# A hybrid decoder trunk on eight cores: weight loads spread over a stage, rotary transfers reordered, two normalizations moved

## The chip, the cores and the metric

The kernel runs on one Trainium2 chip, on 8 of its cores. Each core takes two of the sixteen sequences and does the whole layer for them; the cores exchange nothing. The metric is the device time of the slowest core in microseconds (us). The engines are TensorE (PE in the profile, PEld for its weight loads), VectorE (DVE), ScalarE (ACT), GpSimd (POOL) and SyncE (SP). Two of them issue DMAs here: SP (queue q1) and POOL (queue q0); only POOL's convert float32 in memory to bfloat16 on chip.

## The reference, cut to what matters

```python
h = rmsnorm(x, norm_in_g)
cq, ckv, kr, gate_mla, gq, gk, gv, gk_low, gate_gla, merge_a, merge_b = split_in(h @ w_in)
# MLA: 8 heads, 64 + 32 rotary dimensions, causal softmax over 2048 positions
q = rmsnorm(cq) @ w_uq;  kv = rmsnorm(ckv) @ w_ukv
o_mla = mla_attention(q_nope, rope(q_rope), k_nope, rope(kr), v)
y_a = (o_mla * silu(gate_mla)) @ w_mla_br
# GLA: 4 heads, chunked linear attention with decay
o_gla = rmsnorm(gla_chunked(gq, gk, gv, log_sigmoid(gk_low @ w_gk_up + b_gk) / 16))
y_b = (o_gla * silu(gate_gla)) @ w_gla_br
merged = sigmoid(merge_a) * y_a + sigmoid(merge_b) * y_b
x = x + merged @ w_out
x = x + sigmoid(rmsnorm(x) @ w_ple_gate) * rmsnorm(p @ w_ple)
return rmsnorm(x, final_norm_g)
```

x is (16, 2048, 1024) float32, p (16, 2048, 256).

## The kernel before, in words

**Three stages.** A core's 4096 tokens are worked through in three stages without a barrier between them: `pass_M` (normalization, low-rank projections, MLA attention; about the first 587 us of the span), `pass_G` (gates, GLA; to about 917 us) and `pass_P` (merge, output, per-layer embedding, final norm). Every engine runs its own program; they meet at semaphores, and the order on each engine is the order of the code.

**The MLA stage** has 8 blocks b of 512 tokens, four to a sequence. While the attention of block b runs in 16, 32, 48 or 64 steps (`steps`), TensorE fills in the projections of block b + 1, a few matmuls after each step. The fill is a list of units, `UNITS`: T0 to T3 (transposes of the normalized tiles), L0 to L2 and K0, K1 (low-rank projections), S0, S1 (sums of squares over the rank, from which ScalarE makes the root `rq`), R (rotary keys), Q0 to Q3, X0, X1 (rotary queries), N0 to N3 (keys), V0 to V3. Each engine has a function `after(b, u)` that does its part of a unit. Blocks 0 and 4 begin a sequence, so that their first step needs their own keys; the others need theirs later. The short attention blocks, with 16 steps, are 0 and 4, and in them blocks 1 and 5 are prepared. The projections alternate between banks 6 and 7 of PSUM, so that a late evacuation on DVE stops TensorE two units later.

DVE normalizes the four x tiles of the block after (`norm(b + 1, t)`, line 614) behind the units that `normed_beside` names: tiles 0 and 1 when S0's sum is there, tiles 2 and 3 when S1's is, before DVE scales `ckvn` (line 652) and copies the queries (line 676). SP loads the x tiles of two blocks ahead behind the units that `loaded_behind` names, after a wait for the normalization of the tile whose buffer it reuses.

SP's part of the rotary work: behind X1 it waits for POOL's rotated queries, writes both halves to DRAM (`rot<-qr`, line 463), waits for each half to have landed, reads it back with heads and dimensions changed over (`qT<-rot`, line 467), and then issues the eight loads of the next block's cosines and sines (`angles`, `cs<-tr`, line 436). Behind N3 it waits for the key copy on DVE, moves the odd heads (`kT<-kT`, line 454), waits for that, and spreads the rotary keys over the heads (`kT<-kr`, line 458). The first scores of a block (line 387) wait for `q_rope`, those with the block's own keys for `k_rope`.

**The GLA stage** has 8 units u of 512 tokens, in four windows t each. In unit u TensorE runs the projections of unit u (LG, V, Q, K, G, in the order of `WINDOWS`, line 841 and 839 for V, 830 for LG) beside the chunks of unit u - 1; M0 to M3 (line 822) are the MLA gates of the next unit. Three PSUM banks rotate through these. Beside it the MLA outputs are divided by their denominators: `load_pair(m)` on SP reloads one pair of heads (`hu<-raw`, lines 952 and 954) into one of two buffers, ScalarE takes Ln and Exp of the denominators (lines 1076, 1078), POOL multiplies twice (lines 986, 991), and `ua_done(m)` lets SP load pair m + 2. ScalarE does this between its evacuations of V (1035, 1047) and of the gates (1052, 1057). POOL's loop over n = 0 to 31 does the root of chunk n (lines 1011, 1013), and for the first two of each four also two pairs.

The six weights of the last stage are loaded by POOL at the start of this stage, one after the other without a wait: `wP` (4 MB on chip), `wo`, `wpg` (2 MB each), `wml`, `wgl_` (1 MB each), `wpl`. Their first reader is `early_merge` in the ninth round, at about 917 us. `wgate`, read by M0 to M3, is loaded by POOL at the start of the kernel, last of the first weights.

Of the kernel before, what the change touches and what calls it, by code (L numbers as in the profile page):

```python
# [36 lines left out]
def _program(known):  # L37
# [14 lines left out]
    w_mla = din("w_mla", [512, D])  # L52
    w_gla = din("w_gla", [512, D])
# [34 lines left out]
    with top:  # L88
# [55 lines left out]
        def pass_M(wreg, g_early):  # L144
# [8 lines left out]

            def normed_beside(b, u):

                return ((u[1],) if u[0] == "V" else ()) if b == 0 else {("S", 0): (0, 1), ("S", 1): (2, 3)}.get(u, ())

            def loaded_behind(b, u):

                return ((u[1],) if u[0] == "V" else ()) if b == 0 else {("Q", 0): (0, 1), ("Q", 1): (2, 3)}.get(u, ())  # L160

            PIECES = {"T": 8, "L": 8, "K": 8, "S": 3, "R": 8, "X": 3, "N": 2, "V": 2, "Q": 3}

# [48 lines left out]
            with contextlib.ExitStack() as st_:  # L212
# [212 lines left out]
                def sync(sp):  # L425
# [12 lines left out]
                    def after(b, u):  # L438
                        if b + 2 < 8:
                            for t in loaded_behind(b, u):  # L440
                                load(b + 2, t)
                        if u == ("T", 3):
                            sp.wait_ge(*hT_full.at(b, 3))
                            sp.dma_start(out=hu[b, :, 0:8, :], in_=hT[:]).then_inc(*h_out.mark(b, by=16))
                        elif u == ("Q", 3):
                            sp.wait_ge(*proj_cp.at(b, "Q", 3))
                            sp.dma_start(out=qT[b % 2][0:64, 1:8:2, :], in_=qT[b % 2][64:128, 0:8:2, :]).then_inc(*q_odd.mark(b, by=16))
                        elif u == ("X", 0):
                            sp.wait_ge(*kr_mul.at(b, 2))
                            sp.dma_start(out=gl[b], in_=kr[112:128, :]).then_inc(*g_out.mark(b, by=16))  # L450
                        elif u == ("N", 3):
                            cols = slice(slot(b) * 128, slot(b) * 128 + 512)
                            sp.wait_ge(*proj_cp.at(b, "N", 3))
                            sp.dma_start(out=kT[0:64, 1:8:2, cols], in_=kT[64:128, 0:8:2, cols]).then_inc(*k_odd.mark(b, by=16))
                            sp.wait_ge(*k_odd.at(b))
                            for r in range(2):
                                sp.wait_ge(*kr_rot.at(b, r))
                                sp.dma_start(out=kT[64 + 16 * r:80 + 16 * r, :, cols],
                                             in_=kr[32 * r:32 * r + 16, :].unsqueeze(1).broadcast_to([16, 8, 512])).then_inc(*k_rope.mark(b, by=16))
                        elif u == ("X", 1):  # L460
                            for r in range(2):
                                sp.wait_ge(*q_rot.at(b, r))
                                sp.dma_start(out=rot[b, r], in_=qr[:, r, :]).then_inc(*q_kept[r].mark(b, by=16))
                            sp.wait_ge(*q_odd.at(b))
                            for r in range(2):
                                sp.wait_ge(*q_kept[r].at(b))
                                sp.dma_start(out=qT[b % 2][64 + 16 * r:80 + 16 * r, :, :], in_=rot[b, r].rearrange("(h i) n -> i h n", h=8)).then_inc(*q_rope.mark(b, by=16))
                            if b + 1 < 8:
                                angles(b + 1)

# [23 lines left out]
                def gpsimd(pool):  # L494
# [38 lines left out]
                    pool.dma_start(out=wkr[:], in_=kchunks(w_kr)).then_inc(*w_at["wkr"].mark(0, by=16))  # L533
                    pool.dma_start(out=wkk[:], in_=kchunks(w_ukvk)).then_inc(*w_at["wkk"].mark(0, by=16))
                    pool.dma_start(out=wkv[:], in_=kchunks(w_ukvv)).then_inc(*w_at["wkv"].mark(0, by=16))
                    pool.dma_start(out=wgate[:], in_=wi[:, :, 672:1184]).then_inc(*wG_in[3].mark(0, by=16))
                    for u in FIRST:
                        after(0, u)
                    for b in range(8):
                        if b == 7:  # L540
                            pool.wait_ge(*proj_ps.at(7, "V", 3))
                            pool.dma_start(out=wG[:, :, 0:1024], in_=wi[:, :, 1184:2208]).then_inc(*wG_in[0].mark(0, by=16))
                            pool.dma_start(out=wG[:, :, 1024:1536], in_=wi[:, :, 2224:2736]).then_inc(*wG_in[1].mark(0, by=16))
                            pool.dma_start(out=wg17[0:17, :], in_=w_gk17).then_inc(*wG_in[2].mark(0, by=16))
                        units = ended(b)
                        for k, (i, j) in enumerate(steps(b)):
                            if i and j == 2:
                                pair_end(b, i - 1)
                            if b and (i, j) == (0, 2):
                                pair_end(b - 1, 3)  # L550
                            if b + 1 < 8:
                                for u in units[k]:
                                    after(b + 1, u)
# [55 lines left out]
                def vector(dve):  # L609
# [20 lines left out]
                    def after(b, u):  # L630
# [38 lines left out]
                        elif kind == "V":  # L669
                            dve.tensor_copy(out=V[:, slot(b, c), :, 0:3:2, :],  # L670
                                            in_=ps[bank[b, u]].rearrange("p (i two d) -> p i two d", two=2, d=64)).then_inc(*proj_cp.mark(b, *u))
                            for t in normed_beside(b, u):
                                norm(b + 1, t)
                        else:
                            dst = qT[b % 2] if kind == "Q" else kT[:, :, slot(b) * 128:slot(b) * 128 + 512]
                            dve.tensor_copy(out=dst[:, 2 * c, :], in_=ps[bank[b, u]][:]).then_inc(*proj_cp.mark(b, *u))

                    def pair_end(b, i):
                        dve.wait_ge(*pv.at(at_step[b, i, nk(b) - 1]))
# [31 lines left out]
        def pass_G(wreg, pre, hu_first, g_early):  # L711
# [11 lines left out]
            with contextlib.ExitStack() as st_:  # L723
# [257 lines left out]
                def gpsimd(pool, opening):  # L981
# [9 lines left out]
                        pool.tensor_tensor(out=ua[:, i, :], in0=orow[c], in1=den[c], op=ALU.mult).then_inc(*ua_done.mark(m))  # L991

                    last(pool, *PREPARED)
                    pool.dma_start(out=wP[:], in_=wi[:, :, 2736:4784]).then_inc(*w_at["wP"].mark(0, by=16))
                    pool.dma_start(out=wo[:], in_=kchunks(w_out)).then_inc(*w_at["wo"].mark(0, by=16))
                    pool.dma_start(out=wpg[:], in_=kchunks(w_pg)).then_inc(*w_at["wpg"].mark(0, by=16))
                    pool.dma_start(out=wml[:], in_=kchunks(w_mla)).then_inc(*w_at["wml"].mark(0, by=16))
                    pool.dma_start(out=wgl_[:], in_=kchunks(w_gla)).then_inc(*w_at["wgl_"].mark(0, by=16))
                    pool.dma_start(out=wpl[:], in_=kchunks(w_ple)).then_inc(*w_at["wpl"].mark(0, by=16))
                    last(pool, *STORED)  # L1000
                    pool.memset(powg[:, 0, :], EPS).then_inc(*powg_set.mark(0))
                    pool.memset(powg[:, 1, :], -0.5).then_inc(*powg_set.mark(1))
# [3 lines left out]
                    for n in range(32):  # L1006
# [7 lines left out]
                        if u < 7 and t < 2:  # L1014
                            pair(4 * (u + 1) + 2 * t)
                            pair(4 * (u + 1) + 2 * t + 1)
                        if u == 7:
                            opening(pool, 0, t)

# [814 lines left out]
```

## Time and profile before

| | before |
|---|---|
| median of 2 timed runs | 1554.85 us (1552.8 to 1556.91) |
| the profiled execution | 1557.33 us |
| its span, slowest core (6) | 1555.8 us; fastest core (7) 1537.5 us |
| TensorE busy | 1342.9 us (86%) |
| ScalarE, DVE, POOL busy | 786.2, 748.0, 429.9 us |
| DMA moved | 165.45 MB, mean 106 GB/s |

Busy times say how long an engine had an instruction in hand. The timed runs and the profiled execution are device times; the span is the profile's, from the first to the last instruction on the core. TensorE has the largest share and makes up 69% of the chain of work that ended last, so the place to look is where it is idle.

### The profile page before, as it was taken

Reading aid. Unit: us, or ns where it says so; the run is one execution under the profiler, and the core shown is the slowest. Engines: PE = TensorE matmul, PEld = TensorE weight load, DVE = VectorE, ACT = ScalarE, POOL = GpSimd, SP = SyncE. Lnnn points to the kernel's source line nnn. Section 1 sums busy time; section 2 is a strip of 40 time slices with the busy share of each in tenths; the row PEclk is TensorE's granted clock in tenths of the full one; section 3 lists DMA queues with packets and bytes.
Section 4 is the critical chain, followed back from the end, with each engine's and each line's share of the span. In section 5 each row is a group of like instructions: output and inputs, shape, how many; then the busy total and the mean of one; then the engine's idle time right before and its main releaser. Section 6 shows DMA issues by size and latency. Waiting matters only on the chain.

```text
span 1555.8 us, 25412 instructions; the slowest of 8 cores (1537.5 to 1555.8 us)
## 1 busy us (share of the span) xinstructions
PE 1342.9 (86%) x7103; PEld 638.4 (41%) x7240; DVE 748.0 (48%) x1023; ACT 786.2 (51%) x1172; POOL 429.9 (28%) x570
## 2 busy tenths in 40 slices
PE   2558889987889996778999978999999999999994
PEld 1234444443434442334444434444444444444442
DVE  4654645346452301245555454455555555555555
ACT  1244586964647794546666542343344444444334
POOL 2211211102111102123334332333333333333322
PEclk9788999999999998899999999999999999999998
DMA  8754434133340628973333234223131323231311
GB/s 167 152 153 123 130 95 143 42 103 132 106 116 28 138 75 166 204 173 109 123 110 110 82 109 152 85 58 113 58 113 58 112 66 122 74 108 59 100 32 55
DMA packets 65572, 165.45 MB, mean 106 GB/s; under 512 B 8719, under 2 KB 28448, under 8 KB 62240
## 3 DMA queue, kind: packets, MB, share of 16 engines
q1 hardware_dynamic: 44544, 127.04, 26.0%
q0 software_dynamic: 20896, 36.78, 11.9%
q8 instruction: 67, 1.10, 0.3%
q14 instruction: 65, 0.53, 0.1%
HBM read 124.41 MB, written 53.08 MB: 114 GB/s over the span
## 4 chain that ended last, share of the span: by engine, by line
PE 69%; issue 8%; DVE 7%; DMA 6%; ACT 6%; POOL 1%; SPq 1%; DVEq 0%; ACTq 0%; POOLq 0%
PE ps L1297 14%; PE ps L1304 7%; PE ps L1419 7%; PE ps L1445 6%; PE ps L387 6%; PE ps L406 6%; PE ps L841 5%; PE ps L303 5%; PE ps L822 3%; DMA hu<-raw 3%; ACT pT L591 2%; PE ps L347 2%; PE ps L1436 2%; DVE oc L683 1%; DMA hTG<-x 1%
## 5 line engine op out<-in xcount | busy, mean ns | idle before, releaser
L591 ACT ACTIVATE pT<-ps 128x1024 bf16<-128x1024 f32 (+1 forms) x320 | 276.8, 892 | 179.1 <-PE ps L390 110.2
L387 PE MATMUL ps<-qT,kT 96*128 96x512 bf16 (+3 forms) x640 | 183.4, 356 | 28.9 <-DMA kT<-kr 19.3
L406 PE MATMUL ps<-pT,V 128*128 128x512 bf16 (+3 forms) x618 | 166.7, 357 | 7.7 <-DVE oc L683 6.6
L841 PE MATMUL ps<-hTG,wreg 128*128 128x512 bf16 x497 | 120.3, 397 | 27.7 <-ACT vs L1047 11.4
L1297 PE MATMUL ps<-hu,wP 128*128 128x512 bf16 x502 | 121.0, 382 | 3.1 <-issue 2.0
L1297 PE MATMUL ps<-wreg,wP 128*128 128x512 bf16 x494 | 118.9, 379 | 0.9
L1445 PE MATMUL ps<-wpg,x1nT 128*128 128x512 bf16 x502 | 115.0, 379 | 3.5 <-ACT x1nT L1595 3.0
L1323 ACT ACTIVATE sa<-ps 128x512 bf16<-128x512 f32 x112 | 66.3, 592 | 91.8 <-DVE t L1330 50.1
L387 PEld LDWEIGHTS ps<-qT,kT 96*128 96x128 bf16 x640 | 63.1, 99 | 111.5 <-issue 73.7
L303 PE MATMUL ps<-hT,wreg 128*128 128x512 bf16 x370 | 99.6, 393 | 10.4 <-DVE hT L637 7.2
L1527 POOL TENSOR_TENSOR stP<-stP,powc 128x1 f32<-128x1 f32 x64 | 32.4, 507 | 223.5 <-ACT junkP L1609 205.3
L1602 ACT ACTIVATE sig<-ps,stP 128x1024 f32<-128x1024 f32 x32 | 35.6, 1112 | 108.5 <-PE ps L1445 108.5
L1330 DVE TENSOR_TENSOR t<-ps,sa 128x512 bf16<-128x512 f32 x112 | 74.4, 684 | 29.3 <-PE ps L1304 27.7
L841 PEld LDWEIGHTS ps<-hTG,wreg 128*128 128x128 bf16 x512 | 50.4, 101 | 91.1 <-issue 40.5
L406 PEld LDWEIGHTS ps<-pT,V 128*128 128x128 bf16 x640 | 58.4, 99 | 59.9 <-issue 16.8
L1670 DVE SCALAR_TENSOR_TENSOR et<-ps,stP,gple_bc 128x1024 f32<-128x1024 f32 x32 | 41.1, 1284 | 81.0 <-POOL stP L1529 81.0
L683 DVE COPY oc<-ps 128x512 f32<-128x512 f32 x64 | 41.2, 685 | 72.6 <-PE ps L406 71.8
L1445 PEld LDWEIGHTS ps<-wpg,x1nT 128*128 128x128 bf16 x512 | 50.0, 98 | 63.2 <-issue 3.3
L1297 PEld LDWEIGHTS ps<-hu,wP 128*128 128x128 bf16 x512 | 49.9, 99 | 62.4 <-issue 4.6
L523 POOL DMA_DIRECT2D raw<-oc x32 | 23.5, 735 | 186.4 <-DVE oc L683 181.7
L1297 PEld LDWEIGHTS ps<-wreg,wP 128*128 128x128 bf16 x512 | 50.1, 98 | 60.4 <-issue 0.2
L1609 ACT ACTIVATE junkP<-xtP 128x1024 bf16<-128x1024 f32 x28 | 29.6, 1057 | 86.1 <-DVE xtP L1680 86.1
(184 smaller groups left out, 2409.8 us busy)
## 6 DMA issues: line engine op xcount, KB each, us to landing
raw<-oc POOLq DMA_DIRECT2D x32, 512.0 KB, 4.3
xtP<-x SPq DMA_DIRECT2D x28, 512.0 KB, 4.7
out<-xtP SPq DMA_DIRECT2D x28, 512.0 KB, 2.9
xt<-x SPq DMA_DIRECT2D x16, 512.0 KB, 5.5
hTG<-x SPq DMA_DIRECT2D x16, 512.0 KB, 5.8
hu<-hT SPq DMA_DIRECT2D x8, 1024.0 KB, 4.4
hTG<-hu SPq DMA_DIRECT2D x8, 1024.0 KB, 7.9
hu<-raw SPq DMA_DIRECT2D x32, 256.0 KB, 4.1
```

Source lines behind the costliest of these rows:

```text
L303: ins = pe.matmul(ps[o][0:width, :], lhsT=w[:, k, col:col + width], rhs=hT[:, k, :], start=k == 0, stop=k == 7)
L387: ins = pe.matmul(ps[o][:, c0:512], lhsT=kT[0:96, 2 * i + hh, T * 128:(T + 1) * 128], rhs=qT[b % 2][0:96, 2 * i + hh, c0:512], start=True, ...
L406: ins = pe.matmul(ps[o][:, c0:512], lhsT=V[:, T, i, hh:hh + 2, :].rearrange("p a d -> p (a d)"), rhs=pT[f % 4][:, hh, c0:512], start=j == ...
L591: act.activation(out=pT[f % 4][:, :, c0:512], in_=big[:, score_bank(f):score_bank(f) + 2, c0:512], func=AF.Exp, scale=SCALE).then_inc(*pro ...
L683: dve.tensor_copy(out=oc[i % 2][:, hh, :], in_=ps[out_bank(b, i) + hh][:]).then_inc(*o_cp.mark(b, i, hh))
L841: ins = pe.matmul(ps[o][:], lhsT=wG[:, k, col:col + 128], rhs=hT[:, k, :], start=k == 0, stop=k == 7)
L1297: ins = pe.matmul(ps[b][:], lhsT=wP[:, k, w * 1024 + m * 128:w * 1024 + (m + 1) * 128], rhs=hus[g % 2][:, k, :], start=k == 0, stop=k == 7)
L1304: ins = pe.matmul(ps[b][:], lhsT=(wml, wgl_)[w][:, c, m * 128:(m + 1) * 128], rhs=hus[g % 2][:, 8 + 4 * w + c, :], start=c == 0, stop=c == 3)
L1323: act.activation(out=gate_at(g, m, w), in_=ps[bank["mrg", g, m, w]][:], func=AF.Sigmoid).then_inc(*gated.mark(g, m, w))
L1330: dve.tensor_tensor(out=prod_at(g, m, w), in0=ps[bank["y", g, m, w]][:], in1=gate_at(g, m, w), op=ALU.mult).then_inc(*prod.mark(g, m, w))
L1419: ins = pe.matmul(ps[b + half][:], lhsT=mgs[g % 2][:, m, cs], rhs=wo[:, m, half * 512:(half + 1) * 512], start=m == 0, stop=m == 7)
L1445: ins = pe.matmul(ps[pg_bank(n) + half][:], lhsT=x1nT[n % 2][:, c, :], rhs=wpg[:, c, half * 512:(half + 1) * 512], start=c == 0, stop=c == 7)
```

## The change

POOL no longer loads the six weights at the start of the GLA stage, but from within its loop: `wP` after n = 2, `wo` after 6, `wpg` after 10, `wml` and `wgl_` after 14, `wpl` after 18. `wgate` is loaded before block 2 of the MLA stage instead of at the start. On SP, the way back of the rotary queries moves from X1 to N3, between the move of the odd key heads and the wait for it; the angle loads stay at X1. DVE normalizes tile 2 behind N3 and tile 3 behind V3 (for b >= 1), and SP loads x tiles 2 and 3 of the block two ahead behind V3.

```diff
-                return (...) if b == 0 else {("S", 0): (0, 1), ("S", 1): (2, 3)}.get(u, ())
+                return (...) if b == 0 else {("S", 0): (0, 1), ("N", 3): (2,), ("V", 3): (3,)}.get(u, ())
             def loaded_behind(b, u):
-                return (...) if b == 0 else {("Q", 0): (0, 1), ("Q", 1): (2, 3)}.get(u, ())
+                return (...) if b == 0 else {("Q", 0): (0, 1), ("V", 3): (2, 3)}.get(u, ())
 # SyncE, u == ("N", 3)
                             sp.dma_start(out=kT[0:64, 1:8:2, cols], in_=kT[64:128, 0:8:2, cols]).then_inc(*k_odd.mark(b, by=16))
+                            sp.wait_ge(*q_odd.at(b))
+                            for r in range(2):
+                                sp.wait_ge(*q_kept[r].at(b))
+                                sp.dma_start(out=qT[b % 2][64 + 16 * r:80 + 16 * r, :, :], in_=rot[b, r].rearrange("(h i) n -> i h n", h=8)).then_inc(*q_rope.mark(b, by=16))
                             sp.wait_ge(*k_odd.at(b))
 # SyncE, u == ("X", 1)
                                 sp.dma_start(out=rot[b, r], in_=qr[:, r, :]).then_inc(*q_kept[r].mark(b, by=16))
-                            sp.wait_ge(*q_odd.at(b))
-                            for r in range(2):
-                                sp.wait_ge(*q_kept[r].at(b))
-                                sp.dma_start(out=qT[b % 2][64 + 16 * r:80 + 16 * r, :, :], in_=rot[b, r]...).then_inc(*q_rope.mark(b, by=16))
                             if b + 1 < 8:
                                 angles(b + 1)
 # GpSimd, MLA stage
-                    pool.dma_start(out=wgate[:], in_=wi[:, :, 672:1184]).then_inc(*wG_in[3].mark(0, by=16))
                     for u in FIRST:
                         after(0, u)
                     for b in range(8):
+                        if b == 2:
+                            pool.dma_start(out=wgate[:], in_=wi[:, :, 672:1184]).then_inc(*wG_in[3].mark(0, by=16))
 # VectorE: the loop over normed_beside now stands behind the copies of N and V
+                        if b + 1 < 8 and kind in ("N", "V"):
+                            for t in normed_beside(b, u):
+                                norm(b + 1, t)
 # GpSimd, GLA stage
                     last(pool, *PREPARED)
-                    pool.dma_start(out=wP[:], in_=wi[:, :, 2736:4784])...
-                    ... (wo, wpg, wml, wgl_, wpl likewise)
                     last(pool, *STORED)
 # in the loop over n, behind the pairs
+                        if n == 2:
+                            pool.dma_start(out=wP[:], in_=wi[:, :, 2736:4784]).then_inc(*w_at["wP"].mark(0, by=16))
+                        elif n == 6:
+                            pool.dma_start(out=wo[:], in_=kchunks(w_out)).then_inc(*w_at["wo"].mark(0, by=16))
+                        elif n == 10:
+                            pool.dma_start(out=wpg[:], in_=kchunks(w_pg)).then_inc(*w_at["wpg"].mark(0, by=16))
+                        elif n == 14:
+                            pool.dma_start(out=wml[:], ...); pool.dma_start(out=wgl_[:], ...)
+                        elif n == 18:
+                            pool.dma_start(out=wpl[:], in_=kchunks(w_ple)).then_inc(*w_at["wpl"].mark(0, by=16))
```

## Rows read from the trace of the kernel before

**Rows 1.** Busy by stretch, core 6: PE, PEld, DVE, ACT, POOL, clock, DMA, GB/s

```profile
587.00:647.00 60.00, 39.72 (x158) 16.50 (x160) 8.69 (x19) 21.37 (x32) 15.39 (x17) 0.83 0.96 187
```

**Rows 2.** Table of waits: us in total, times, longest

```profile
ACT hu L1076 <- DMA hu<-raw: 52.0, 18, 8.4
...
PE ps L387 <- DMA kT<-kr: 19.3, 3, 14.2
```

**Rows 3.** Timeline of PE, GLA stage: start, us, instructions, idle before and releaser

```profile
616.81 2.72 PE L841 MATMUL ps<-hTG,wreg 128*128 128x512 bf16 x6 [11.42 <-ACT vs L1047]
...
635.87 3.57 PE L841 MATMUL ps<-hTG,wreg 128*128 128x512 bf16 x8 [8.21 <-ACT sgg L1057]
...
647.79 0.90 PE L830 MATMUL ps<-gkl,wg 17*128 17x512 bf16 x2
...
679.13 0.58 PE L896 MATMUL ps<-ident,on 128*128 128x128 bf16 x4 [8.14 <-ACT sgg L1057]
...
692.68 0.72 PE L830 MATMUL ps<-gkl,wg 17*128 17x512 bf16 x2
```

**Rows 4.** Chain of work that ended last, GLA stage: start, us, what

```profile
724.98 1.94 PE ps L822 x9
...
729.87 0.67 PE ps L830 x2
```

**Rows 5.** Timeline of ACT, GLA stage

```profile
601.74 1.05 ACT L1042 ACTIVATE enb<-cum 128x1024 f32<-128x1024 f32 x1
...
616.10 0.57 ACT L1047 CAST vs<-ps 128x512 bf16<-128x512 f32 x1
```

**Rows 6.** Timeline of SyncE's queue, GLA stage

```profile
595.08 0.34 SPq L952 DMA_DIRECT2D hu<-raw  x1
...
744.57 0.32 SPq L952 DMA_DIRECT2D hu<-raw  x1
```

**Rows 7.** DMA issues: KB each, median us from issue to landing

```profile
hu<-raw SPq DMA_DIRECT2D x32, 256.0 KB, 4.1
...
wP<-w_in POOLq DMA_DIRECT2D x1, 4096.0 KB, 39.9
...
qT<-rot SPq DMA_DIRECT2D x16, 128.0 KB, 3.0
...
wo<-w_out POOLq DMA_DIRECT2D x1, 2048.0 KB, 55.3
```

**Rows 8.** Timeline of POOL, GLA stage

```profile
589.67 0.92 POOL L994 DMA_DIRECT2D wP<-w_in  x1 [0.24 <-issue]
...
719.53 0.20 POOL L1011 TENSOR_TENSOR stG<-stG,powg 128x4 f32<-128x4 f32 x1 [0.92 <-DVE stG L1176]
...
729.36 0.20 POOL L1011 TENSOR_TENSOR stG<-stG,powg 128x4 f32<-128x4 f32 x1 [8.48 <-DVE stG L1176]
...
748.92 1.16 POOL L986 TENSOR_TENSOR hu<-hu 128x512 f32<-128x512 f32 x1 [0.53 <-DMA hu<-raw]
```

**Rows 9.** Timeline of SyncE's queue, MLA stage

```profile
188.24 5.32 SPq L436 DMA_DIRECT2D cs<-tr  x8
...
329.72 1.51 SPq L467 DMA_DIRECT2D qT<-rot  x2
331.32 3.63 SPq L436 DMA_DIRECT2D cs<-tr  x8
...
391.05 4.12 SPq L436 DMA_DIRECT2D cs<-tr  x8
```

**Rows 10.** Timeline of PE, MLA stage: a query unit and three blocks' first scores

```profile
116.57 0.58 PE L347 MATMUL ps<-cqn,wreg 128*128 128x512 bf16 x1 [4.83 <-DVE qT L676]
...
193.16 0.59 PE L387 MATMUL ps<-qT,kT 96*128 96x512 bf16 x2
...
343.00 0.58 PE L387 MATMUL ps<-qT,kT 96*128 96x512 bf16 x1 [3.85 <-DMA kT<-kr]
...
395.01 0.59 PE L387 MATMUL ps<-qT,kT 96*128 96x512 bf16 x2
```

**Rows 11.** Timeline of DVE, MLA stage: tiles 2 and 3 normalized

```profile
111.50 3.01 DVE L614 SCALAR_TENSOR_TENSOR hn<-hTG,stM,gin_bc 128x1024 bf16<-128x1024 f32 x2
```

More of the change, by code:

```diff
@@ L154, in normed_beside @@
             def normed_beside(b, u):
-                return ((u[1],) if u[0] == "V" else ()) if b == 0 else {("S", 0): (0, 1), ("S", 1): (2, 3)}.get(u, ())
+                return ((u[1],) if u[0] == "V" else ()) if b == 0 else {("S", 0): (0, 1), ("N", 3): (2,), ("V", 3): (3,)}.get(u, ())
             def loaded_behind(b, u):
-                return ((u[1],) if u[0] == "V" else ()) if b == 0 else {("Q", 0): (0, 1), ("Q", 1): (2, 3)}.get(u, ())
+                return ((u[1],) if u[0] == "V" else ()) if b == 0 else {("Q", 0): (0, 1), ("V", 3): (2, 3)}.get(u, ())
             PIECES = {"T": 8, "L": 8, "K": 8, "S": 3, "R": 8, "X": 3, "N": 2, "V": 2, "Q": 3}
@@ L463, in after @@
                                 sp.dma_start(out=rot[b, r], in_=qr[:, r, :]).then_inc(*q_kept[r].mark(b, by=16))
-                            sp.wait_ge(*q_odd.at(b))
-                            for r in range(2):
-                                sp.wait_ge(*q_kept[r].at(b))
-                                sp.dma_start(out=qT[b % 2][64 + 16 * r:80 + 16 * r, :, :], in_=rot[b, r].rearrange("(h i) n -> i h n", h=8)).then_inc(*q_rope.mark(b, by=16))
                             if b + 1 < 8:
@@ L671, in after @@
                                             in_=ps[bank[b, u]].rearrange("p (i two d) -> p i two d", two=2, d=64)).then_inc(*proj_cp.mark(b, *u))
-                            for t in normed_beside(b, u):
-                                norm(b + 1, t)
                         else:
@@ L993, in gpsimd @@
                     last(pool, *PREPARED)
[L994 to L999, printed above, removed]
                     last(pool, *STORED)
@@ L1016, in gpsimd @@
                             pair(4 * (u + 1) + 2 * t + 1)
+                        if n == 2:
[5 more added lines that the diff above has]
+                        elif n == 14:
+                            pool.dma_start(out=wml[:], in_=kchunks(w_mla)).then_inc(*w_at["wml"].mark(0, by=16))
+                            pool.dma_start(out=wgl_[:], in_=kchunks(w_gla)).then_inc(*w_at["wgl_"].mark(0, by=16))
+                        elif n == 18:
+                            pool.dma_start(out=wpl[:], in_=kchunks(w_ple)).then_inc(*w_at["wpl"].mark(0, by=16))
                         if u == 7:
```

## The prediction

> **What bounds the kernel now.** I read the core table first (all eight cores within 1.2%, so the slowest stands for the rest), then busy time by stretch, the table of waits, and the engines' timelines where the tensor engine stands still. TensorE is the engine of the chain, so a change gains only where it closes a hole in TensorE's row. The first 60 us of the GLA stage have the big ones: TensorE is busy 39.7 of 60 us at a mean granted clock of 0.83, while the DMA engines are 96% busy [rows 1]; two units later a unit takes 37 us [rows 3, 4]. The table of waits names the cause: ScalarE's Ln of the denominators (line 1076) waits 52 us for the reloads `hu<-raw` [rows 2]. ScalarE works in order, so each such wait also holds back the evacuations queued behind it, and TensorE runs out of banks: 11.42, 8.21 and 8.14 us of idle time, released by ScalarE's V and gate evacuations [rows 3]. The waiting reloads are small, but POOL starts at 589.7 [rows 8] to queue six weight loads, and the largest alone is in flight for 39.9 us [rows 7].
>
> In the MLA stage the holes are smaller: SyncE's serial order before the first scores of a sequence (3.85 us at 343.0), and a DVE queue in which two normalizations stand ahead of the query copy (4.83 us at 116.6, and the like in block 5, which has the same shape) [rows 9, 10].
>
> **Part 1, weights one by one.** In unit 0 of GLA, without the weights, the first two reloads land in about the 4.1 us that such loads take on the median [rows 7]. They are issued at 595.1 [rows 6] and have landed before ScalarE ends its exponentials at 602.8 [rows 5]. From there I rebuild the order: Ln and Exp of two pairs, 4 x 0.63, then the V copy: 606.0 (before: 616.7 [rows 5]). TensorE's hole shrinks from 11.4 to 0.6 us. POOL's two products (1.16 us [rows 8] and a little more) free the buffers at 606.6 and 609.1; with 4.1 us each the third and fourth pair land by 613.2, ScalarE ends them at 614.5, then table load and the first gate: 616.6. TensorE needs that bank at 614.7 (five groups of eight matmuls, 1.73 us each by 1.94 for nine [rows 4], from 606.0), so 1.9 us of the 8.2 remain. Five more groups of 1.73 end at 625.3, where they ended at 647.7 before [rows 3]: **22.0 us** gained, half-speed stretches included.
> Unit 1, from one LG product (line 830) to the next, runs from 647.8 to 692.7, the next unit to 729.9 [rows 3, 4]: 44.9 against 37.1 us. Its excess of **7.8 us** is the 8.14 us hole, reloads waiting again, and goes too, since nothing heavy is now issued before n == 2.
> What is late next: `wP` (4 MB) goes out after n == 2, which by the place of that step (719.5 and one operation more, in a unit that ends at 729.9 [rows 4, 8]) is about 9 us before a unit's end. The next unit's third and fourth reload are issued 14.7 us into it (744.6 against 729.9 [rows 4, 6]), 24 us after `wP`. If `wP` is in flight for 39.9 us as now, both collide with it. They have next to no slack: even in a quiet unit POOL's product waits 0.53 us on the reload's side [rows 8]. I bound the damage between nothing (gone in time) and 11.4 (unit 0's worst hole), and take unit 1's 7.8: **7.8 us lost**. `wo` takes 15.4 us (55.3 less 39.9 [rows 7]), under 24; the others are no larger, so I cost them at nothing. Their issues on POOL, 0.92 us each, fall into a wait of 8.48 us ahead of its next step [rows 8]; without that cover the six would cost 5.5 us. The last load goes out at n == 18, a hundred us before the merge reads it.
> That 39.9 us is a duration under mixed traffic. The Trainium skill, DMA: Bandwidth & Descriptors, "Anatomy of one DMA", puts a GpSimd-issued transfer at 2.0 us plus bytes over 436 GB/s; by that an estimate for `wP` is 12 to 21 us (4 MB written, 8 MB read), no collision, and 1524 us in place of 1532.
> Net of part 1: 22.0 + 7.8 - 7.8 = **22.0 us gained**.
>
> **Part 2, `wgate`.** It leaves the start of the kernel, where it is last in POOL's queue and nobody waits for it, and goes out before block 2, whose reader is 400 us away: nothing gained. In its new place it meets the rotary transfers of block 2; counted there.
>
> **Part 3, rotary transfers.** SyncE no longer waits between the query rows' way out and their way back. That block (1.6 us, from 329.7 to the angles at 331.3) leaves the front of the angle loads [rows 9], and with it the key copy comes earlier; the two transfers back are issued while the key copy lands, in time in which SyncE waited. Where scores wait for the keys (blocks 0 and 4: 14.2 and 3.85 us, of which 1.7 and 1.6 go [rows 2, 10]) this gains **3.3 us**, and the third of the waits of [rows 2], the 1.2 us left of 19.3, in block 5, vanishes: **1.2 us**.
> The price: query rows are now behind eight angle issues and the key copy on SyncE. Block 5: angles from 389.4 (391.05 less 1.65), 4.1 us, key copy at 393.5, second row transfer 1.1 us on, landing 3.0 us [rows 7, 9]: 397.6. Its first scores start at 395.0 [rows 10], 0.7 later with part 4. TensorE waits 1.9 us where it waited for nothing. Block 2: angles from 186.6, 5.3 us, landing at 196.0, plus 0.9 as my allowance for `wgate` beside it, against 193.2 plus 0.6: 3.1 us [rows 9, 10]. Blocks 1, 3 and 6 by the same sum give 1.5, 0.8 and 0.6 (their angle loads take 3.6 to 4.0 us); block 7 has no angle loads and nothing is lost. Together **7.9 us lost**, by bounds from 0 (all landed in time) to 23 (the rows start moving only when the key copy has landed, 3 us more at each of the five).
>
> **Part 4, two tiles normalized later.** In blocks 1 and 5 DVE's two normalizations (3.0 us in the queue from 111.5 [rows 11]) stand between the root, which ScalarE has ready, and the query copy that TensorE waits for: 2.9 us each, **5.8 gained**. In blocks 2, 3, 4 and 6 DVE waits for ScalarE's root afterwards anyway: nothing. In the new place the one behind key copy 3 delays the V copies by 0.6 us in the two short blocks, **1.2 lost**; the one behind V copy 3 falls into DVE's wait for the next transposes (uncovered it would cost some 1.5, half of the 3.0, a block). The x loads of tiles 2 and 3, moved behind it on SyncE, have some 15 us until their sums of squares.
>
> **Sum.** MLA: 3.3 + 1.2 + 5.8 - 7.9 - 1.2 = 1.2 gained. With part 1: 23.2 us. The profiled execution took 1557.33 us (span 1555.8), 2.5 above the median of the two timed runs; 1557.3 - 23.2 = 1534.1, against the median 1554.85 **1532 us**.
>
> **Rivals.** A change of 2% (31 us) is about what a measurement of this kernel can tell from no change.
> *A, as summed,* 1532, its own range 1526 to 1541: chance 0.50.
> *B, `wP` is gone before the reloads.* With fewer transfers beside it it takes under 24 us; the 7.8 us loss falls away: 1524. For it: 39.9 us were measured at 96% DMA load. Against it: in its new place it shares the engines with two pairs of reloads, a store and the next `hT` (2.5 MB by their shapes), not much less than now. 0.20.
> *C, the query rows land late.* They queue behind the key copy rather than beside it, adding 3 us at each of five boundaries: 1547. Against it: reloads in a quiet stretch land in 4.1 us although several are in flight. 0.13.
> *D, slower.* Every unit with a weight load in flight loses 7.8 us, five units, 39 us, against 29.8 saved: with MLA's 1.2 that is 1563, slower than before. The place is ScalarE's line 1076 in units 2 to 6, and the point from which it decides is a weight load in flight over 24 us. Only `wP` was. 0.05.
> *E, it does not do what it says.* The holes stay because the reloads are slow for another reason (all cores reload at once): 1554. Against it: reloads of the same size land in 4.1 us later. 0.07. The Trainium skill, same page, "SWDGE vs HWDGE vs iDMA", says each DMA engine alternates between the queue that POOL feeds and SyncE's; that is a mechanism for the slow reloads of unit 0 and so against E.
> The last 0.05 lies around these.
>
> Range: 1520 to 1547, from B with half of the rotary losses absent to C; some 0.06 below and 0.14 above. Over 2% faster (under 1523.8) needs B and a little more: 0.16. Over 2% slower (above 1586) only a wider D: 0.02. Within: 0.82.
>
> **What would show it.** Right: TensorE's holes of 11.4 and 8.2 us at 590 to 640 at most 3 us together; unit 1 at 37 us; a hole of 5 to 9 us in unit 2, released by a gate evacuation, with reloads of about 10 us under `wP`; first scores of blocks 2 and 5 waiting for `qT<-rot`; 116.6's hole near 1.9. Wrong: no hole in unit 2 (B), holes in units 3 to 6 as well (D), a hole over 4 us at each boundary of MLA blocks (C).

## The result: 1559.79 us, within 2% of the kernel before

The changed kernel takes 1559.79 us at the median, the kernel before, measured beside it, 1555.33 us. The ratio is 1.0023, 95% interval [1.0012, 1.0034]: 3.6 us slower, far within the 2%, where 23 us less were forecast. The measured time lies outside the range of 1520 to 1547. The profiled execution took 1568.59 us; on core 3, whose page it is, the mean granted clock was 0.78 to 0.82 from 420 to 540 us where core 0 had 0.96, so the rows of after below are core 0's (span 1550.1 us). Ratios, here and below, leave out executions in which a whole die ran at a lower clock, which the medians hold, but not those, some 10 us longer, in which a few cores did; of the kernel before these are 3 of 15 beside the runs of one part alone and 20 of 36 beside the later runs, where a ratio can thus show several us of gain too many.

Where each step shows best is TensorE's row. First the timeline of TensorE in the MLA stage of the changed kernel, core 0, the first score product of blocks 0 to 6 (start, us, instructions, and in brackets the idle time before with its releaser):

```profile
82.78 0.59 PE L387 MATMUL ps<-qT,kT 96*128 96x512 bf16 x1 [12.67 <-DMA kT<-kr]
134.00 1.01 PE L387 MATMUL ps<-qT,kT 96*128 96x512 bf16 x2 [3.62 <-DMA qT<-rot]
205.87 1.01 PE L387 MATMUL ps<-qT,kT 96*128 96x512 bf16 x2 [8.53 <-DMA qT<-rot]
277.89 0.59 PE L387 MATMUL ps<-qT,kT 96*128 96x512 bf16 x2 [3.23 <-DMA qT<-rot]
359.34 0.38 PE L387 MATMUL ps<-qT,kT 96*128 96x512 bf16 x1 [2.56 <-DMA kT<-kr]
410.50 1.01 PE L387 MATMUL ps<-qT,kT 96*128 96x512 bf16 x2 [3.72 <-DMA qT<-rot]
475.63 0.59 PE L387 MATMUL ps<-qT,kT 96*128 96x512 bf16 x2 [1.86 <-DMA qT<-rot]
```

Blocks 0 and 4 wait for their keys a little less than before [rows 2, 10]. Blocks 1, 2, 3, 5 and 6, which went straight on, now wait for `qT<-rot`, 21 us in all. Behind three of these waits two products take 1.01 us where they take 0.59 us at the full clock.

The same view of the GLA stage, core 0:

```profile
625.08 8.79 PE L843 MATMUL ps<-hTG,wreg 128*128 128x512 bf16 x39 [0.50 <-ACT vs L1054]
635.21 1.89 PE L843 MATMUL ps<-hTG,wreg 128*128 128x512 bf16 x8 [1.34 <-ACT sgg L1064]
...
668.54 3.40 PE L843 MATMUL ps<-hTG,wreg 128*128 128x512 bf16 x15 [0.32 <-ACT sgg L1064]
...
715.97 0.58 PE L898 MATMUL ps<-ident,on 128*128 128x128 bf16 x4 [12.33 <-ACT sgg L1064]
716.83 5.06 PE L843 MATMUL ps<-hTG,wreg 128*128 128x512 bf16 x15 [0.28 <-issue]
```

The three holes of [rows 3] (11.42, 8.21 and 8.14 us) are 0.50, 1.34 and 0.32 us, and eight products take 1.89 us where they took 3.57 us. In unit 2 a hole of 12.33 us has opened, and the fifteen products behind it take 5.06 us instead of 3.40. The table of waits, core 0 (us in total, times, longest), shows both stages at once:

```profile
ACT hu L1083 <- DMA hu<-raw: 31.3, 15, 8.3
PE ps L387 <- DMA qT<-rot: 21.0, 5, 8.5
PE ps L387 <- DMA kT<-kr: 15.2, 2, 12.7
```

The wait for reloads fell to 31.3 us from 48.3 us on the same core (52.0 on core 6 [rows 2]); the wait for query rows had no row in the table of before [rows 2].

Medians over the eight cores of the stage marks, taken from the traces (a block runs from its first score to the next block's, a unit from one line 830 product to the next; line 832 in the changed kernel): the first score of block 7 starts at 522.1 us before and 543.6 after, 21.5 late. GLA's first units take 53.2, 46.8 and 36.4 us before, 31.5, 35.9 and 49.6 after, and GLA as a whole 318 and 300 us: 18 won. What follows GLA is the same in both within 2 us. The two stages cancel to within 3 us.

### The profile page after: what moved, and what is told of

The parts are those of the page before. It is cut to its first block, busy times and chain, and to the rows that moved or that the text cites. A ratio compares the mean times of both kernels' runs of the same rounds, so it can differ in the third digit from the quotient of the medians.

```text
span 1567.0 us, 25549 instructions; the slowest of 8 cores (1545.9 to 1567.0 us)
## 1 busy us (share of the span) xinstructions
PE 1372.2 (88%) x7240; PEld 646.6 (41%) x7240; DVE 747.3 (48%) x1023; ACT 787.8 (50%) x1172; POOL 429.9 (27%) x570
## 3 DMA queue, kind: packets, MB, share of 16 engines
q0 software_dynamic: 20896, 36.78, 12.2%
## 4 chain that ended last, share of the span: by engine, by line
PE 66%; issue 7%; ACT 7%; DVE 6%; DMA 6%; POOL 3%; SPq 2%; DVEq 0%; ACTq 0%; POOLq 0%
PE ps L1304 14%; PE ps L1426 7%; PE ps L1311 7%; PE ps L1452 6%; PE ps L387 6%; PE ps L406 6%; PE ps L303 5%; PE ps L824 4%; PE ps L843 3%; DMA qT<-rot 2%; DMA hu<-raw 2%; PE ps L1443 2%; SPq L436 2%; PE ps L347 2%; ACT pT L592 1%
## 5 line engine op out<-in xcount | busy, mean ns | idle before, releaser
L387 PE MATMUL ps<-qT,kT 96*128 96x512 bf16 (+3 forms) x640 | 193.2, 373 | 45.9 <-DMA qT<-rot 21.8
L406 PE MATMUL ps<-pT,V 128*128 128x512 bf16 (+3 forms) x640 | 177.1, 368 | 4.9 <-DVE oc L685 4.8
L1304 PE MATMUL ps<-hu,wP 128*128 128x512 bf16 x512 | 124.2, 387 | 3.0 <-DMA hu<-hu 2.5
L303 PE MATMUL ps<-hT,wreg 128*128 128x512 bf16 x384 | 106.3, 406 | 9.0 <-DVE hT L638 9.0
L1609 ACT ACTIVATE sig<-ps,stP 128x1024 f32<-128x1024 f32 x32 | 35.7, 1115 | 108.5 <-PE ps L1452 108.5
L1677 DVE SCALAR_TENSOR_TENSOR et<-ps,stP,gple_bc 128x1024 f32<-128x1024 f32 x32 | 41.1, 1284 | 80.5 <-POOL stP L1536 80.5
L647 DVE COPY low<-ps 128x512 f32<-128x512 f32 x40 | 27.6, 691 | 99.9 <-PE ps L303 99.9
```

What stands on the lines that cost most here:

```text
L303: ins = pe.matmul(ps[o][0:width, :], lhsT=w[:, k, col:col + width], rhs=hT[:, k, :], start=k == 0, stop=k == 7)
L387: ins = pe.matmul(ps[o][:, c0:512], lhsT=kT[0:96, 2 * i + hh, T * 128:(T + 1) * 128], rhs=qT[b % 2][0:96, 2 * i + hh, c0:512], start=True, ...
L406: ins = pe.matmul(ps[o][:, c0:512], lhsT=V[:, T, i, hh:hh + 2, :].rearrange("p a d -> p (a d)"), rhs=pT[f % 4][:, hh, c0:512], start=j == ...
L1304: ins = pe.matmul(ps[b][:], lhsT=wP[:, k, w * 1024 + m * 128:w * 1024 + (m + 1) * 128], rhs=hus[g % 2][:, k, :], start=k == 0, stop=k == 7)
```

## The experiments

In all of them the numbers for MLA are the start of block 7's first score, median of the cores (before: 522.1).

**Part 1 alone: the six GLA weights one by one.**

```
-pool.dma_start(out=wP[:], ...); ... wo, wpg, wml, wgl_, wpl    # behind PREPARED
+if n == 2: ... wP   # then wo at 6, wpg at 10, wml and wgl_ at 14, wpl at 18
```

> The kernel before with part 1 alone (the six output weights loaded one by one through the GLA stage). Theory: the GLA part did nearly what was forecast and the MLA part gave it back. In the changed kernel's trace units 0 and 1 are 21.7 and 10.9 us shorter (medians of the cores) and unit 2 is 13.2 us longer, so alone it should be 19 us faster than before: about 1536. Rival: the gain in GLA only exists because the MLA stage ended later or in another state (less DMA left over), and alone it gives under 8 us.

Measured: 1540.33 us, ratio 0.9878 [0.9804, 0.9952]. MLA ends as before (522.3), units 0 to 2 take 31.5, 35.7 and 49.5 us. Timeline of TensorE, core 0, unit 2:

```profile
695.90 0.58 PE L896 MATMUL ps<-ident,on 128*128 128x128 bf16 x4 [11.92 <-ACT sgg L1062]
```

Units 0 to 2 together are 19.7 us shorter than before, in the whole change 19.4, and the ratio gives 19. So part 1 is worth alone what it is worth in the change, and the loss of MLA comes from the other parts.

**Part 2 alone: the gate weight ahead of block 2.**

```
 # GpSimd, MLA stage
-pool.dma_start(out=wgate[:], in_=wi[:, :, 672:1184])...    # at the start
+if b == 2: pool.dma_start(out=wgate[:], in_=wi[:, :, 672:1184])...
```

> The kernel before with part 2 alone (wgate loaded before block 2). Theory: the load is in flight for some 13 us and slows what is beside it, but with the rotary rows in their old place, ahead of the angle loads, these have landed before the scores; at most 2 us lost, about 1556. Rival: the load itself costs the 8 to 10 us of block 2's boundary, whatever the order of the rows: 1564.

Measured: 1564.37 us, ratio 1.0045 [1.0012, 1.0078], MLA 529.5: 7 us slower, as the rival of the expectation has it, by a load of which I had written that it costs nothing. In the rotary order of before, the first scores of block 2 now wait. Timeline of TensorE, core 1:

```profile
198.82 1.01 PE L387 MATMUL ps<-qT,kT 96*128 96x512 bf16 x2 [6.76 <-DMA qT<-rot]
```

and what the transfers of that boundary (185 to 210 us) took, core 1 (KB each, median us from issue to landing; `wreg` of 1024 KB is the gate weight, which shares that tile):

```profile
wreg<-w_in POOLq DMA_DIRECT2D x1, 1024.0 KB, 17.0
cs<-tr SPq DMA_DIRECT2D x8, 64.0 KB, 7.2
qT<-rot SPq DMA_DIRECT2D x2, 128.0 KB, 8.0
```

The rows are in flight for 8.0 us where their median before was 3.0 [rows 7], and 3.7 at this boundary on this core. The load is queued by POOL at the very moment at which SyncE sends the rows out and back.

**Part 3 alone: the rows' way back behind the key copy.**

```
 # SyncE, u == ("N", 3), behind kT<-kT
+for r in range(2): ... sp.dma_start(out=qT[b % 2][...], in_=rot[b, r]...)
 # SyncE, u == ("X", 1), ahead of the angles
-for r in range(2): ... sp.dma_start(out=qT[b % 2][...], in_=rot[b, r]...)
```

> The kernel before with part 3 alone (the way back of the rotary queries behind the key copy). Theory: first scores wait 3 to 5 us in blocks 1, 2 and 5, about 2 in 3 and 6, 15 us in all, less 4 gained at blocks 0, 4 and 5: 11 us slower, 1566. Rival, the prediction's own sum (7.9 lost, 4.5 gained): 1558.

Measured: 1618.05 us median, ratio 1.0101 [0.9986, 1.0216], MLA 539.1: 17 us later. The ratio is too wide to decide; the marks and rows of its profiled execution are what is read here. It gained at blocks 0 and 4 what was forecast (waits of 12.69 and 2.50 us against 14.7 and 3.9), and lost at the other five 4.25, 2.90, 2.45, 5.06 and 2.72 us of waits (core 0): 17.4, against 7.9. How block 1 gets there, on SyncE's queue, core 3:

```profile
126.21 3.60 SPq L436 DMA_DIRECT2D cs<-tr  x8
129.91 0.64 SPq L454 DMA_DIRECT2D kT<-kT  x1
130.71 1.83 SPq L458 DMA_DIRECT2D qT<-rot  x2
```

and on the chain of waits in that stretch (start, us, what):

```profile
131.58 4.88 DMA qT<-rot
136.47 0.24 issue
136.71 1.01 PE ps L387 x2
```

The second row transfer is issued at 131.58, 1.7 us after the key copy, and lands at 136.46, 6.6 us after it; the forecast had 1.1 to its issue and 3.0 in flight, 4.1 in all.

**Part 4 alone: two tiles normalized behind the copies.**

```
-{("S", 0): (0, 1), ("S", 1): (2, 3)}
+{("S", 0): (0, 1), ("N", 3): (2,), ("V", 3): (3,)}      # normed_beside
-{("Q", 0): (0, 1), ("Q", 1): (2, 3)}
+{("Q", 0): (0, 1), ("V", 3): (2, 3)}                     # loaded_behind
```

> The kernel before with part 4 alone (tile 2 normalized behind N3, tile 3 behind V3, x tiles 2 and 3 loaded behind V3). Theory: the holes before the query units of blocks 1 and 5 shrink from 4.8 to about 2 us, the V units wait 0.6 us longer: 4 to 5 us faster, 1551. Rival: the norm behind V3 and the later x loads delay the next block's transposes, and nothing is left: 1555 to 1558.

Measured: 1554.33 us, ratio 0.9973 [0.9941, 1.0005], MLA 519.3. Timeline of TensorE, core 0, block 1:

```profile
113.25 0.38 PE L347 MATMUL ps<-cqn,wreg 128*128 128x512 bf16 x1 [2.44 <-DVE qT L674]
```

A hole of 4.83 us [rows 10] is 2.44. The 4.6 us forecast stand against 2.8 on MLA's mark and 4.2 by the ratio, whose interval holds 1, so that the reading rests on the mark and the hole. Part of the gain is lost again in blocks 1 and 5. TensorE's V products (line 361), which waited for nothing there before, now wait 0.9 us for the V copies in each; the forecast had this cost for the two short blocks alone, where the wait grew from 1.8 to 2.3 us (medians of the cores). The parts add up: 7.4 + 17.0 - 2.8 = 21.6 us against the 21.5 that MLA loses in the whole change.

**Part 1 with `wP` in two halves, at n == 2 and n == 6, the others four steps later.**

```
+if n == 2:   pool.dma_start(out=wP[:, :, 0:1024], in_=wi[:, :, 2736:3760])...mark(0)
+elif n == 6: pool.dma_start(out=wP[:, :, 1024:2048], in_=wi[:, :, 3760:4784])...mark(1)
+elif n == 10: ... wo        # then wpg at 14, wml and wgl_ at 18, wpl at 22
```

> Part 1 alone with wP in two halves, one after n = 2 and one after n = 6, each other weight one slot later (wpl after n = 22). Theory: unit 2's 13 us come from wP being in flight for 41 us, over the reloads that start 24 us after it; a half takes under 24 us. Unit 2 then takes 36 to 37 us instead of 49.5, no other unit grows, and the kernel takes 13 us less than with part 1 alone: about 1523. Rival: any weight load delays a unit, or the time is the price of 4 MB whenever they are moved, and units 2 and 3 grow by 6 us each: 1536.

Measured: lowest time 1528.93 us (median 1579.98), no ratio; the reading is of its profiled execution. Timeline of TensorE, core 0, the first product of two units, and the DMA issues of 600 to 800 us:

```profile
655.84 0.72 PE L830 MATMUL ps<-gkl,wg 17*128 17x512 bf16 x2
...
692.14 0.73 PE L830 MATMUL ps<-gkl,wg 17*128 17x512 bf16 x2
```

```profile
wP<-w_in POOLq DMA_DIRECT2D x2, 2048.0 KB, 20.0
```

Unit 2 takes 36.3 us, and no other unit grows (36.4 to 36.6 us). Half of `wP` is gone 20 us after its issue, ahead of the reloads that follow `wP` by 24 us. What these reloads (the third and fourth of unit 2) take shows the meeting itself. DMA issues of core 0, the whole change at 694 to 699 us, then this run at 670 to 675 us:

```profile
hu<-raw SPq DMA_DIRECT2D x2, 256.0 KB, 12.8
```

```profile
hu<-raw SPq DMA_DIRECT2D x2, 256.0 KB, 3.1
```

**Both halves at n == 2.** Half-size transfers differ in more than their time, so this tells the size from the meeting.

```
+if n == 2:
+    for half in range(2): pool.dma_start(out=wP[:, :, 1024 * half:1024 * half + 1024], ...)
```

> The GLA weights one by one (part 1 alone), with wP loaded as two halves, both at unit 2, one right after the other. Theory (what unit 2 loses is the meeting of 4 MB in flight with the unit's reloads, however they are cut): unit 2 takes about 49 us as with one transfer, the kernel 1536 to 1540 us. Rival (half-size transfers themselves let the reloads pass): unit 2 takes 37 us, the kernel about 1524 us.

Measured: 1536.62 us, ratio 0.9863 [0.9812, 0.9914], unit 2 47.6 us. TensorE, core 0, and the DMA issues of 600 to 800 us:

```profile
694.15 0.58 PE L896 MATMUL ps<-ident,on 128*128 128x128 bf16 x4 [11.82 <-ACT sgg L1063]
```

```profile
wP<-w_in POOLq DMA_DIRECT2D x2, 2048.0 KB, 32.2
```

The hole is back. The 32.2 us are the middle between the two halves: the first landed after 23.3 us, the second after 41.1, as late as the one transfer did. The two 256 KB reloads beside them (673 to 678 us) are in flight for 12.2 us. It is the 4 MB in flight when the third and fourth reload go out, however they are cut.

**The whole change, with the gate weight at the start again.**

> The changed kernel with wgate back at the start (parts 1, 3 and 4). Theory: wgate's load and the later rotary rows meet at the boundary of block 2, which costs more than the rows alone: block 1 takes 63 us as in the run with the rows alone, not 72: about 1551. Rival: the loss at that boundary is the late rows' own, 1558.

Measured: 1572.52 us median, ratio 0.9974 [0.9926, 1.0021], MLA 537.2 against 543.6; block 1, at whose end the load stood, takes 65.2 us against 71.7. The interval of the ratio holds both times of the expectation, so the 6.4 us rest on the mark.

**The whole change, with the gate weight in the middle of block 2.**

```
-if b == 2: pool.dma_start(out=wgate[:], ...)          # ahead of the block
+if b == 2 and (i, j) == (1, 2): pool.dma_start(out=wgate[:], ...)
```

> The whole change, but with the gate weight's load (wgate) issued in the middle of block 2, away from the block boundary at which the whole change has it (ahead of the rotary transfers of block 2). Theory (the load costs nothing by itself; it costs by meeting the rotary transfers): block 2's first score waits some 4 us instead of 8, block 2 is some 6 us shorter than with the whole change, and the time is that of the whole change with the load at the start, about 1552 us, ratio about 0.996. Rival (the load costs wherever in the attention it lies, by what it takes from the DMA engines): as the whole change, 1560 us.

Measured: 1555.34 us, ratio 0.9965 [0.9931, 0.9999], MLA 538.9. Timeline of TensorE, core 0, block 2's first score:

```profile
196.88 1.01 PE L387 MATMUL ps<-qT,kT 96*128 96x512 bf16 x2 [3.25 <-DMA qT<-rot]
```

What the transfers of the boundary (185 to 210 us) took, of the whole change and of this kernel, both core 0:

```profile
wreg<-w_in POOLq DMA_DIRECT2D x1, 1024.0 KB, 16.3
...
cs<-tr SPq DMA_DIRECT2D x8, 64.0 KB, 6.6
...
kT<-kT SPq DMA_DIRECT2D x1, 256.0 KB, 10.4
qT<-rot SPq DMA_DIRECT2D x2, 128.0 KB, 10.2
```

```profile
cs<-tr SPq DMA_DIRECT2D x8, 64.0 KB, 3.0
...
kT<-kT SPq DMA_DIRECT2D x1, 256.0 KB, 4.7
qT<-rot SPq DMA_DIRECT2D x2, 128.0 KB, 3.8
```

The same load, away from the boundary, costs next to nothing (1.7 us against the load at the start, on MLA's mark). At the boundary the small transfers that go out beside it, the angles, the key copy and the rows' way back, take two to three times as long. That is the mechanism of part 2.

**Part 3 with the rows behind the angle loads but ahead of the key copy.** This parts the two things that the rows were put behind.

```
 # SyncE, u == ("N", 3)
+for r in range(2): ... sp.dma_start(out=qT[b % 2][...], in_=rot[b, r]...)
 sp.wait_ge(*proj_cp.at(b, "N", 3))
 sp.dma_start(out=kT[0:64, 1:8:2, cols], ...)
```

> Part 3 with the rows' way back behind the angle loads but ahead of the key copy. It tells apart what made the rows late. Theory: three costs add up, the eight angle issues (2.0 us net), SyncE's issue of the key copy (0.8) and landing beside it (4.9 us instead of 3.0 from issue). Without the last two the rows land 3 us earlier: stalls of 1 to 2 us at blocks 1 and 5, under 1 at the others, about 1556 to 1558. Rival: the angle issues alone are to blame, and the stalls stay at 3 to 5 us: 1570.

Measured: ratio 1.0087 [1.0046, 1.0128], MLA 537.8. Timeline of TensorE, core 0, blocks 1 and 5:

```profile
136.30 1.01 PE L387 MATMUL ps<-qT,kT 96*128 96x512 bf16 x2 [2.28 <-DMA qT<-rot]
...
409.93 1.01 PE L387 MATMUL ps<-qT,kT 96*128 96x512 bf16 x2 [3.07 <-DMA qT<-rot]
```

The five waits sum to 9.8 us against 17.4 behind the key copy. So the key copy makes 7.6 us of them and the angle loads the rest; by the ratio the time is near the rival's. But MLA ends hardly sooner: 15.7 us late with 9.8 us of waits. The 25 us from block 5's first score on, core 0, of the kernel before and of this one (us; PE, PEld, DVE, ACT, POOL busy; granted clock; DMA share; GB/s), show why:

```profile
395.00:420.00 25.00, 21.09 (x134) 11.18 (x135) 8.61 (x13) 17.22 (x26) 4.45 (x10) 1.00 0.42 119
```

```profile
410.00:435.00 25.00, 22.91 (x124) 12.19 (x125) 8.01 (x13) 15.15 (x23) 3.89 (x10) 0.83 0.25 74
```

Behind the wait of 3.07 us the mean granted clock is 0.83 instead of 1.00: TensorE was at its lower level, 1.2 GHz, for part of the stretch, is busy longer and gets through fewer matmuls, and its 1.01 us for two products says so too. From block 0's first score to block 7's the medians of the cores are 440.2 us before and 455.1 here, TensorE's idle time 62.5 and 72.2 us, its busy time 376.5 and 381.7 us for the same matmuls, the mean granted clock 0.946 and 0.932. So of some 15 us about 10 are waits and 5 are the same work done more slowly. A wait at these boundaries costs more than its own length.

**Weights in halves, norms, rows behind the key copy in blocks 0 and 4 alone.** Weights with `wP` in halves, the norms moved, the gate weight at the start, and the new place of the rows in blocks 0 and 4 alone (`if b % 4 == 0`), where the keys are what is late.

```
 # SyncE, u == ("N", 3), behind kT<-kT
+if b % 4 == 0: ... qT[b % 2][...] <- rot[b, r]
 # SyncE, u == ("X", 1)
-... qT[b % 2][...] <- rot[b, r]
+if b % 4: ... qT[b % 2][...] <- rot[b, r]
```

> Weights one by one with wP halved, part 4, wgate at the start, and the rotary rows behind the key copy only in blocks 0 and 4, whose first scores wait for the keys anyway. Theory, by adding: 32 us from the weights, 4 from part 4, 2.5 from the rows (14.2 to 12.7 and 4.0 to 2.6 at the two boundaries): 1517. Rival: the parts get into each other's way (the holes that one leaves are what another closed) and a third of it is lost: 1529.

Measured: 1524.25 us, ratio 0.9753 [0.9693, 0.9814], which does not decide whether it is 2% faster, MLA 514.2, units 31.6, 35.7 and 36.3. No block waits for its rows any more, and on core 0 blocks 0 and 4 wait 12.74 and 2.40 us for their keys instead of 14.71 and 3.86: the new place of the rows gains where the keys are late and costs where they are not.

**The angles behind the keys' way in.** The gain of part 3 came only from getting the angle loads' front off the key copy by 1.6 us; this takes all eight off it and leaves the rows where they were.

```
 # SyncE, u == ("N", 3), behind the two kT<-kr
+if b + 1 < 8: angles(b + 1)
 # SyncE, u == ("X", 1), behind the two qT<-rot
-if b + 1 < 8: angles(b + 1)
```

> The kernel before with one move: the rotary angles of the next block are issued on SyncE behind the keys' way into the transposed key tile (kT<-kr), no longer ahead of the key copy. The rows keep their old place. Theory (the forecast's first term of part 3, that the eight angle loads ahead of the key copy cost their issue time where a block's first score waits for it): the key copy starts 3.8 us sooner; that shows at blocks 0 and 4, where TensorE waits for kT<-kr, and a little at block 5, together 5 to 8 us, so 1547 to 1550 us. Rival: the angles are then in flight beside the x loads and the score tiles' transfers and cost as much there; then no change, 1555 us.

Measured: 1543.57 us, ratio 0.9899 [0.9868, 0.993], MLA 513.2, 8.9 us sooner, a little over the 5 to 8 us expected. Timeline of SyncE's queue and of TensorE, core 0:

```profile
324.24 1.51 SPq L469 DMA_DIRECT2D qT<-rot  x2
327.03 0.64 SPq L454 DMA_DIRECT2D kT<-kT  x1
330.29 1.35 SPq L458 DMA_DIRECT2D kT<-kr  x2
331.73 4.68 SPq L436 DMA_DIRECT2D cs<-tr  x8
...
335.06 0.38 PE L387 MATMUL ps<-qT,kT 96*128 96x512 bf16 x1 [1.38 <-DMA kT<-kr]
```

Block 0's wait falls to 10.52 us, block 4's from 3.85 [rows 10] to 1.38, and no block waits for its rows. The ratio gives more than the mark, 11 to 20 us. The median core's span in the two profiled executions is 1549.6 before and 1540.4 here, 9.2 us, so that the mark is the safer reading.

**Weights in halves, norms, angles late.**

```
 # the edits of the norms, of wP at n == 2 and n == 6, and of the angles, together
+elif n == 6: pool.dma_start(out=wP[:, :, 1024:2048], ...)
+if b + 1 < 8: angles(b + 1)        # u == ("N", 3), behind kT<-kr
```

> The GLA weights one by one with wP in two halves, the norms behind the value copies, the gate weight at the start as before, the rows' way back in its old place ahead of the key copy and the angles of the next block behind the keys' way in. Theory: the gains add: GLA 36 us, norms 4 us, angles late as in the run of that move alone, 5 to 8 us; together some 45 us, about 1510 us, ratio 0.971. Rival: the angles' move is worth nothing beside moved norms: 1515 to 1524 us, as the kernel that puts the rows back only in blocks 0 and 4.

Measured: 1512.81 us, ratio 0.9699 [0.9663, 0.9736], MLA 511.8, units 31.7, 35.9 and 36.2. It beats both kernels and meets the sum of its parts (1510): by the marks MLA gains 10.3 us and units 0 to 2 gain 32.6, together 43, where the ratio gives 41 to 52. The holes are those of the parts: on core 0 2.43 us ahead of the query unit of block 1, and 1.45 us ahead of block 4's first score.

## Why the prediction was wrong

The forecast was 23.2 us gained, 3.6 were lost. By its own steps, in us gained:

| step | forecast | measured |
|---|---|---|
| GLA units 0 and 1 | +22.0, +7.8 | +21.7, +10.9 |
| GLA unit 2 | -7.8 | -13.2 |
| gate weight | 0 (0.9 within part 3) | -7.4 alone, -6.4 in the change |
| rotary transfers | +4.5 - 7.9 | -17.0 alone |
| norms | +5.8 - 1.2 | +2.8 to +4.2 |

Three steps failed, and all three are losses priced too low: the rotary transfers by 13.6 us, the gate weight by 6.4 and unit 2 by 5.4, together 25.4 of the 26.8 us between forecast and measurement.

**Units 0 and 1: right.** The six weights queued at 589.67 [rows 8] were what held the reloads, the holes went, and unit 0 came out within 0.3 us of the 22.0 forecast (the forecast's own 647.7 less 625.3 is 22.4). Rival E is refuted. Unit 1 was read off core 6; the median core had a longer one, 46.8 us.

**Unit 2: mechanism right, size wrong.** The failed term is the damage put at "unit 1's 7.8". `wP` was in flight for 41.1 us (39.9 before [rows 7]) and the hole, released by a gate evacuation, is 12.33 us, above the upper bound of 11.4 that I had kept. I had also left out that the fifteen products behind it then run at the lower clock, 1.66 us more. The row of unit 1 was too mild a model: on core 0 its two 256 KB reloads were in flight for 10.5 us, those of unit 2 for 12.8. Rival B, chance 0.20, is refuted by the 41.1 us and the hole, and the two runs with halves show that the meeting makes it: together they lose, apart they don't. The estimate by the Trainium skill, DMA: Bandwidth & Descriptors, "Anatomy of one DMA", of 12 to 21 us for `wP` and so of 1524 us falls with it: the trace does not agree, and its 41.1 us decide. Rival D fell as well: units 3 to 6 take 36.1 to 36.4 us, with `wo` and `wpg` in flight for 23.3 and 24.4 us on core 0 and costing nothing. That was close: the forecast had read 15.4 us for `wo`, and 24 us was the point from which D was to decide.

**The gate weight: a cost put at nothing.** The forecast read "nothing gained" off its old place, and gave its new place an allowance of 0.9 us that no row bore. The weight is 1 MB, and six loads of the same kind stood in the same argument as the cause of 52 us of waiting. I applied that mechanism to GLA and not to a boundary at which SyncE has fifteen small transfers, seven of them on TensorE's way and the other eight in the queue among them. The two loads in the middle of block 2 and at the block's head differ by nothing but the meeting, and by 5 us. The Trainium skill, DMA: Bandwidth & Descriptors, "SWDGE vs HWDGE vs iDMA", says that each DMA engine takes turns between the queue that GpSimd feeds and that of SyncE. A small transfer of SyncE that takes 10.2 us beside a large one of POOL's and 3.8 us without agrees with that, though it does not show the turns themselves.

**The rotary transfers: signs right, size wrong, and the largest miss.** 3.4 us lost were forecast, 17.0 came. The gain at blocks 0 and 4 came, 2.0 and 1.4 us. The failed term is the 7.9 us. It was forecast with the median flight of [rows 7], 3.0 us, which is that of a transfer with nothing beside it; placed beside the key copy it has 256 KB and eight angle loads beside it, and took 4.88 us in block 1, from an issue 0.6 us later than forecast. The excess over the forecast waits is 2.8, 1.6, 3.2 and 2.1 us in blocks 1, 3, 5 and 6 of the run with the rows alone (some 0.6 us of each comes from part 4's later scores, which the forecast counted and that run lacks; in block 2 nothing without the gate weight). Rival C, 3 us more at each of five boundaries, had the right place but only half of the mechanism: taking the key copy out of the way gives 7.6 us back over the five, 1.5 each, and the sign it named, a hole over 4 us at each boundary, is not there (of the five in the changed kernel one on core 0 is over 4 us). With the key copy out of the way the five still wait 9.8 us, so the queue of angle loads was under-priced too. And a lost microsecond was costed as one, while in the run with the rows ahead of the key copy TensorE's busy time grew by 5 us beside 10 us of waits.

**The norms: right in the hole, a cost too many.** The hole closed to 2.44 where 1.9 was forecast, and the two short blocks lost 0.5 us each to the V copies, as forecast. Blocks 1 and 5, which the forecast left out, became 1.8 and 0.9 us longer, 0.9 of each a new wait for the V copies.

What misled the sum as a whole is its asymmetry: each gain was read from a row of the place itself, each loss from a median or a row of another place. C by itself gives 1547; with the gate weight's 6.4 us and unit 2's 5.4 more it is 1559, the measured time, but that is in part luck, since C's 15 us are the sum of a smaller cost of the key copy, the angle queue and the slower matmuls. The chances do not add up either: 0.06 below and 0.14 above the range leave 0.80 within it, not 0.82.

## What to carry to other kernels

A load that is moved out of one crowded place must be followed into its new one: give its time in flight and list every small transfer that is issued within it, however far its own reader is. Price a transfer that is moved behind others by the flights at that place, not by its median, and add the half-speed stretch that a TensorE wait of a few microseconds can bring. Where a queue's serial order makes a consumer wait, look first for what in that queue nobody waits for (here the angles of the next block): moving those alone gave 9 us by the marks, 11 to 20 by its ratio.

## What the runs showed of the hardware

A 1 MB load in POOL's queue, in flight for 16.3 us, stretched a 128 KB transfer of SyncE's from 3.8 to 10.2 us and a 256 KB one from 4.7 to 10.4 us. A load of 4 MB took 41.1 us as one, 41.1 us to the landing of the second of two halves sent together, and 19.9 and 20.1 us for the halves when they went apart. Reloads of 256 KB took 12.8 us beside the 4 MB and 3.1 us without. Behind a TensorE wait of 12.3 us the next fifteen products took 5.06 us instead of 3.40; waits of 2.28 to 8.53 us at block boundaries are followed by two products in 1.01 us instead of 0.59, though not each of them (0.59 behind one of 3.23 us).
